# The last expert's down weights loaded and used in two halves of output columns, with the first layer tile's later low quarters moved behind the normalised output

**Profile.** How to read it: one execution, slowest core, us unless ns; L and a number is a source line. 1 busy time by engine, 2 the same in 40 slices (tenths; PEclk the granted TensorE clock), 3 DMA queues, 4 the chain that set the end, 5 groups by cost and what they waited for, 6 DMA issues and landing times.

```text
span 2230.9 us, 29423 instructions
## 1 busy us (share of the span) xinstructions
PE 1921.5 (86%) x12583; PEld 1414.6 (63%) x12583; DVE 1065.3 (48%) x1267; ACT 685.8 (31%) x777; POOL 37.2 (2%) x25
## 2 busy tenths in 40 slices
PE   9999766667666666666899999999999999999998
PEld 7775222222222222222588899998888889999888
DVE  5763000000000000000487777887777767887776
ACT  4543000000000000000344447454444444845344
POOL 0100000000000000000000001000000000200000
PEclk9999888887887887888999999999999999999999
DMA  9789999999999999999855755555575565545554
GB/s 370 266 342 418 429 429 430 432 431 429 430 429 430 432 431 430 432 431 432 319 189 154 218 174 190 170 206 188 145 229 189 154 205 180 192 170 202 188 153 135
DMA packets 224329, 658.15 MB, mean 295 GB/s; under 512 B 5428, under 2 KB 120548, under 8 KB 207332
## 3 DMA queue, kind: packets, MB, share of 16 engines
q1 hardware_dynamic: 224228, 656.67, 76.2%
HBM read 655.60 MB, written 1.05 MB: 294 GB/s over the span
## 4 chain that ended last, share of the span: by engine, by line
PE 61%; DMA 36%; ACT 1%; DVE 1%; issue 0%; SPq 0%; DVEq 0%; ACTq 0%
PE psum L1325 13%; DMA ring<-in_w_down_e_dram 12%; DMA ring<-in_w_up_e_dram 11%; DMA ring<-in_w_gate_e_dram 10%; PE psum L1458 7%; PE psum L1327 7%; PE psum L1348 5%; PE psum L1349 5%; PE psum L1350 5%; PE psum L1211 4%; PE psum L1460 4%; PE psum L1233 1%; DMA ring<-in_w_ada_dram 1%; PE psum L1422 1%; DMA ring<-in_ffn_w_up_dram 1%; PE psum L1478 1%
## 5 line engine op out<-in xcount | busy, mean ns | idle before, releaser
L2458 DVE TENSOR_TENSOR ring_r<-ring,ring_r 128x2048 fp32r<-128x2048 f32 (+2 forms) x180 | 448.7, 2523 | 85.1 <-ACT ring_r L1806 84.9
L1806 ACT CAST ring_r<-ring 128x2048 fp32r<-128x2048 f32 (+2 forms) x180 | 360.4, 2041 | 301.6 <-PE psum L1460 114.6
L1211 PE MATMUL psum<-ring,work 128*32 128x512 f32 x1520 | 233.6, 762 | 127.5 <-DMA ring<-in_w_up_e_dram 94.4
L1325 PE MATMUL psum<-work_r,ring_r 128*128 128x512 f32 x1280 | 320.6, 392 | 0.0
L1348 PE MATMUL psum<-work_r,ring_r 128*128 128x256 f32 x928 | 263.9, 284 | 1.5 <-DVE ring_r L2458 1.5
L1349 PE MATMUL psum<-work_r,ring_r 128*128 128x256 f32 x928 | 262.4, 283 | 0.0
L1350 PE MATMUL psum<-work_r,ring_r 128*128 128x256 f32 x928 | 262.1, 282 | 0.0
L1325 PEld LDWEIGHTS psum<-work_r,ring_r 128*128 128x128 f32 x1280 | 230.2, 189 | 41.3
L1211 PEld LDWEIGHTS psum<-ring,work 128*32 128x32 f32 x1520 | 53.4, 134 | 260.4 <-issue 144.9
L2435 DVE TENSOR_TENSOR work<-work,psum 128x512 f32<-128x512 f32 x16 | 11.0, 688 | 415.0 <-PE psum L1211 415.0
L1327 PEld LDWEIGHTS psum<-work_r,ring_r 128*128 128x128 f32 x1280 | 174.6, 190 | 12.5
(11 more groups left out here) (345 smaller groups left out, 2195.0 us busy)
## 6 DMA issues: line engine op xcount, KB each, us to landing
ring<-in_w_down_e_dram SPq DMA_DIRECT2D x47, 2048.0 KB, 31.9
ring<-in_w_gate_e_dram SPq DMA_DIRECT2D x23, 4096.0 KB, 33.3
ring<-in_w_up_e_dram SPq DMA_DIRECT2D x22, 4096.0 KB, 36.6
ring<-in_ffn_w_up_dram SPq DMA_DIRECT2D x39, 2048.0 KB, 7.7
ring<-in_w_in_dram SPq DMA_DIRECT2D x25, 2048.0 KB, 7.9
ring<-in_ffn_w_down_dram SPq DMA_DIRECT2D x32, 1408.0 KB, 6.9
work<-in_w_down_e_dram SPq DMA_DIRECT2D x16, 2048.0 KB, 31.8
work<-in_w_up_e_dram SPq DMA_DIRECT2D x8, 4096.0 KB, 35.6
```

What stands on the lines that cost most here:

```text
L1211: mm = pe.matmul(dst[32 * g:32 * g + 32, :], xe[:, 2 * q + k, :], w[:, k, 512 * g:512 * (g + 1)], start=(q == 0 and k == 0), stop=(q == FB ...
L1325: pe.matmul(dst, w_hi[:, k, cols], h_both(k), start=(k == 0), stop=False)
L1806: act.copy(hi_unit(name, unit), raw_unit(name, unit)).then_inc(hi_ready, 1)
L2458: dve.tensor_tensor(lo_unit(name, unit), raw_unit(name, unit), hi_unit(name, unit).bitcast(F32), ALU.subtract).then_inc(lo_ready, 1)
```

**Old kernel.**

| what | value |
|---|---|
| time, median of 3 runs | 2231.35 us (2228.71 to 2232.75) |
| profiled execution, span from the first to the last instruction | 2230.9 us |
| mean granted clock | 0.935 |
| TensorE busy | 1921.5 us, 86% of the span |
| VectorE busy | 1065.3 us, 48% |
| ScalarE busy | 685.8 us, 31% |
| the chain of work that ended last | PE 61%, DMA 36%, ACT 1%, DVE 1% |
| DMA rate, mean over the span | 295 GB/s (about 430 GB/s in the expert stage) |

**Task.**

```python
def expert_choice_moe(h, w_router, w_gate, w_up, w_down):
    ...
    xe = h[b_idx, flat_idx].reshape(B, E, cap, D)
    a = jnp.einsum('becd,edf->becf', xe, w_gate)
    u = jnp.einsum('becd,edf->becf', xe, w_up)
    ye = jnp.einsum('becf,efd->becd', jax.nn.silu(a) * u, w_down)
    ye = ye * gates[..., None].astype(ye.dtype)
    out = jnp.zeros_like(h).at[b_idx, flat_idx].add(ye.reshape(B, E * cap, D).astype(h.dtype))
    return out

# end of first_block
    moe = expert_choice_moe(h, w_router[l], w_gate_e[l], w_up_e[l], w_down_e[l])
    x = x + gate_f * rmsnorm(moe, g_post_ffn[l])

# start of second_block; swiglu_ffn: a, b = split(h @ w_up); (silu(a) * b) @ w_down
    x = x + 0.5 * swiglu_ffn(rmsnorm_2(x, norm_ffn1[l]), ffn1_w_up[l], ffn1_w_down[l])
```

**Modification.** The last expert is taken out of the loops of SyncE, ScalarE and VectorE (TensorE had it apart already). Its four down tiles are loaded as eight halves: first columns 0 to 511 of all four tiles, then columns 512 to 1023. TensorE multiplies the four first halves, then combines chunks 0 to 3 and averages their squares between the second halves; the other chunks are combined after the last second half, whose sum VectorE copies in two parts. ScalarE takes the root ahead of its share of the first layer tile's high part. VectorE's second, third and fourth low quarters of the first layer tile move from ahead of the reciprocal into the loop over the pairs of output chunks, one in each of the pairs `b` = 1, 2 and 3; the two high units of `("upb", 0, 0)` on ScalarE move behind chunks 3 and 5. The wait of `keep_warm` is as it was.

```diff
--- before.py
+++ after.py
@@ -545,6 +545,8 @@
             sem("y_ready"), sem("moe_done"))
         x_moe_ready, y_high_ready, sq_added = sem("x_moe_ready"), sem("y_high_ready"), sem("sq_added")
         first_rows_loaded = sem("first_rows_loaded")
+        low_columns_loaded = ((x_loaded, 32), (router_loaded, 64), (head_loaded, 32), (misc_loaded, 48))
+        low_columns_done = shift_done
         group_done = sem("group_done")
         emptied = {"act": sem("emptied_act"), "dve": sem("emptied_dve")}
         cols_layer = sem("cols_layer")
@@ -690,7 +692,7 @@
                     sp.dma_start(gain_rows[:, 0, :], a["b_ada"][:, 2 * D:3 * D].to_broadcast([P, D])).then_inc(gain_rows_loaded, 16)
                     sp.dma_start(gain_rows[:, 1, :], a["g_post_mix"].to_broadcast([P, D])).then_inc(gain_rows_loaded, 16)
 
-            def expert_weights(e, tiles, turn):
+            def expert_weights(e, tiles, turn, last=False):
 
                 gate = a["w_gate_e"][0][bass.ds(e, 1)].rearrange("a (p k) n -> p (a k) n", p=P)
                 up = a["w_up_e"][0][bass.ds(e, 1)].rearrange("a (p k) n -> p (a k) n", p=P)
@@ -704,17 +706,31 @@
                             sp.wait_ge(tile_done[ring_plan.slot(second)], ahead)
                             w = gate if kind == "gate" else up
                             load(name, pair_view(name, 4, FF), w[:, 2 * q:2 * q + 4, :], turn)
+                    elif kind == "down" and last:
+                        s = ring_plan.slot(name)
+                        sp.wait_ge(tile_done[s], ring_plan.before(name, turn))
+                        sp.sem_inc(slot_granted, 1)
+                        sp.dma_start(slot_view(name, 4, D)[:, :, 0:512], down[:, q][:, :, 0:512]).then_inc(
+                            low_columns_loaded[q][0], 16)
                     elif kind == "down":
                         load(name, slot_view(name, 4, D), down[:, q], turn)
                     else:
                         w = gate if kind == "gate" else up
                         load(name, slot_view(name, 2, FF), w[:, 2 * q:2 * q + 2, :], turn)
+                if last:
+                    for name, _, _ in tiles:
+                        if name[0] == "down":
+                            sp.dma_start(slot_view(name, 4, D)[:, :, 512:D], down[:, name[1]][:, :, 512:D]).then_inc(
+                                loaded[ring_plan.slot(name)], 16)
 
             for e in range(AHEAD):
                 expert_weights(e, lead_tiles[3 * FB * e:3 * FB * (e + 1)], None)
-            with sp.Fori(0, TURNS) as turn:
+            with sp.Fori(0, TURNS - 1) as turn:
                 for j in range(TOGETHER):
                     expert_weights(turn * TOGETHER + (j + AHEAD), turn_tiles[3 * FB * j:3 * FB * (j + 1)], turn)
+            for j in range(TOGETHER):
+                expert_weights((TURNS - 1) * TOGETHER + (j + AHEAD), turn_tiles[3 * FB * j:3 * FB * (j + 1)], TURNS - 1,
+                               j == TOGETHER - 1)
 
             held = [None] * SPLIT_SLOTS
             for tile in layer_tiles():
@@ -1253,10 +1269,72 @@
                     pe.wait_ge(onehot_ready, 2)
                 hidden_products("up", bank[1])
                 hidden_transpose()
+
+                def down_half(q, half):
+
+                    name = ("down", q, j)
+                    if half:
+                        pe.wait_ge(loaded[ring_plan.slot(name)], ring_plan.loaded(name, turn))
+                    else:
+                        if q == 0:
+                            pe.wait_ge(hiddenT_ready, e + 1)
+                        pe.wait_ge(*low_columns_loaded[q])
+                    w = slot_view(name, 4, D)
+                    for b in range(4):
+                        mm = pe.matmul(two_banks[1][32 * b:32 * b + 32, 512 * half:512 * (half + 1)],
+                                       hiddenT[:, b, 32 * q:32 * q + 32], w[:, b, 512 * half:512 * (half + 1)],
+                                       start=(q == 0), stop=(q == FB - 1), skip_group_check=True)
+                    if half:
+                        mm.then_inc(tile_done[ring_plan.slot(name)], 1)
+                    elif q == FB - 1:
+                        mm.then_inc(low_columns_done, 1)
+
+                def combine(c):
+
+                    mm = pe.matmul(moe_acc[:, c, :], y_part[:, P * c:P * (c + 1)], gT_, start=False, stop=True,
+                                   skip_group_check=True)
+                    if c % 2:
+                        mm.then_inc(moe_done, 1)
+
+                def moe_square(c):
+
+                    return pe.matmul(bank[0][:, 0:S], mean_d[:].broadcast_to([P, P]), h[:, c, :], start=(c == 0),
+                                     stop=(c == KD - 1))
+
+                if last:
+                    for q in range(FB):
+                        down_half(q, 0)
+                        if q < FB - 1:
+                            warm(8, 1)
+                    warm(2, 1)
+                    down_half(0, 1)
+                    pe.wait_ge(y_ready, e + 2)
+                    for c in range(4):
+                        combine(c)
+                    down_half(1, 1)
+                    pe.wait_ge(sq_added, 1)
+                    moe_square(0)
+                    moe_square(1)
+                    warm(3, 1)
+                    down_half(2, 1)
+                    warm(9, 1)
+                    down_half(3, 1)
+                    warm(2, 1)
+                    pe.wait_ge(y_high_ready, e + 2)
+                    combine(4)
+                    combine(5)
+                    pe.wait_ge(y_high_ready, e + 3)
+                    combine(6)
+                    combine(7)
+                    for c in (4, 5, 6, 7):
+                        if c % 2 == 0:
+                            pe.wait_ge(sq_ready, c // 2 + 1)
+                        mm = moe_square(c)
+                    mm.then_inc(ms_done, 1)
+                    return
+
                 for q in range(FB):
                     down_products(q)
-                    if last:
-                        warm((5, 7, 10, 2)[q], 0)
 
                 for c in range(KD):
                     if c == 0:
@@ -1275,14 +1353,6 @@
                     expert(turn * TOGETHER + (j + AHEAD), j + AHEAD, turn)
             for j in range(TOGETHER):
                 expert((TURNS - 1) * TOGETHER + (j + AHEAD), j + AHEAD, TURNS - 1, j == TOGETHER - 1)
-
-            for c, first in ((0, True), (1, False), (4, False), (5, False), (6, False), (7, False)):
-                if c == 0:
-                    pe.wait_ge(sq_added, 1)
-                elif c in (4, 6):
-                    pe.wait_ge(sq_ready, c // 2 + 1)
-                mm = pe.matmul(bank[0][:, 0:S], mean_d[:].broadcast_to([P, P]), h[:, c, :], start=first, stop=(c == KD - 1))
-            mm.then_inc(ms_done, 1)
 
             def keep_warm(dst, w, n):
 
@@ -1773,7 +1843,13 @@
             act.sem_inc(gT_ready, 1)
 
 
-            def expert(e, j, turn):
+            def moe_squares(bs):
+
+                for b in bs:
+                    act.wait_ge(moe_done, 4 * (E - 1) + b + 1)
+                    act.activation(h[:, 2 * b:2 * b + 2, :], moe_acc[:, 2 * b:2 * b + 2, :], ACT.Square).then_inc(sq_ready, 1)
+
+            def expert(e, j, turn, last=False):
                 act.wait_ge(gT_done, e + 1)
                 act.copy(gT_, bank[3][:, 0:S]).then_inc(gT_ready, 1)
                 name = ("gate", FB - 1, j)
@@ -1782,14 +1858,22 @@
                 act.wait_ge(hiddenT_done, e + 1)
                 act.copy(hT_, bank[2]).then_inc(hiddenT_ready, 1)
                 name = ("down", FB - 1, j)
+                if last:
+                    act.activation(table[:], mean_d[:], ACT.Sqrt)
+                    act.wait_ge(low_columns_done, 2)
+                    act.copy(y_part[:, 0:512], bank[2]).then_inc(y_ready, 1)
+                    moe_squares(range(4))
+                    return
                 act.wait_ge(tile_done[ring_plan.slot(name)], ring_plan.done(name, turn))
                 act.copy(y_part[:, 0:512], bank[2]).then_inc(y_ready, 1)
 
             for e in range(AHEAD):
                 expert(e, e, 0)
-            with act.Fori(0, TURNS) as turn:
+            with act.Fori(0, TURNS - 1) as turn:
                 for j in range(TOGETHER):
                     expert(turn * TOGETHER + (j + AHEAD), j + AHEAD, turn)
+            for j in range(TOGETHER):
+                expert((TURNS - 1) * TOGETHER + (j + AHEAD), j + AHEAD, TURNS - 1, j == TOGETHER - 1)
 
             def split(name, turn, units=None):
 
@@ -1805,18 +1889,14 @@
                 for unit in units or range(dict(splits.tiles)[name]):
                     act.copy(hi_unit(name, unit), raw_unit(name, unit)).then_inc(hi_ready, 1)
 
-            act.activation(table[:], mean_d[:], ACT.Sqrt)
-            for b in range(4):
-                act.wait_ge(moe_done, 4 * (E - 1) + b + 1)
```

(36 more changed lines are left out.)

**Forecast.** It took the last expert's weights, with saturated DMA engines, as the bound. Layer products 5.1 us later, about 1.1 us won back, gave +4.0 us; with 1.5 us for the clock +5.5 us: 2236.9 us, range 2231.5 to 2241.5.

**After the run.** The edit cost 0.54% of the run time.

The changed kernel takes 2243.16 us (median of 5 runs, 2241.24 to 2243.61) against 2229.15 us before (5 runs): a ratio of 1.0054, 95% interval 1.0043 to 1.0064, which is 12.0 us of slowdown (9.6 to 14.3). The span of the profiled execution is 2240.7 us, 9.8 us more than before; single executions of the kernel before differ by as much as 4 us (2228.71 to 2232.75). The two profiles reach the last expert's down products at almost the same time (1072.25 us before, 1072.60 after), so the times of this stage can be compared directly.

A forecast was written before the change was run, and what follows sets the result against it.

The forecast's parts named there:

- The shorter tail behind the last weights: Last expert, from last half's landing to reciprocal: less work remains, so the reciprocal comes about 3.8 us sooner after the landing.
- Rows of 2 KB: Last expert's down halves: read at 387 GB/s like the layer tiles, so 8.39 MB take about 2 us longer.
- The wait for the second quarter: Ahead of the first layer tile: warming waits for the quarter, about 6.2 us after the reciprocal; layer products 5.1 us later.
- The clock: TensorE, idle some 8 us before the 28 warming products, then runs at a lower clock level: 1.5 us charged.
- VectorE's loop over the pairs of output chunks: Rival in the lowered-wait experiment: the longer loop paces the layer products; less than 3 us gained; no chance given.

The follow-up runs named there:

- the kernel without the fillers: The changed kernel without the unused warming products among the last expert's down products; those ahead of the first layer tile stay, with their wait: 2237.22 us, 1.0029 to before.

**Why the prediction was right in its direction and too small.**

The prediction forecast a slowdown of 5.5 us, to 2236.9 us, with 2241.5 us as the upper end. Measured were 2243.16 us, 0.54% or 12.0 us slower, above that end. The direction and one of two mechanisms, the later second quarter, were right; the other mechanism was missed.

**The main cause, in two parts of about equal size.** First, the warming products that the change places between the last expert's down products take TensorE's time when the weights are already there. They make up 9.5 us of the chain of waits between 1072.6 and 1092.5 us, in which no DMA stands. Without them ScalarE's root of the norm started 6.95 us sooner, and the kernel was 1.0029 times the time before instead of 1.0054. Second, 28 further warming products wait for the second low quarter of the first layer tile, which the change moved behind the second pair of output chunks: TensorE idles 8.03 us, and the products then take 5.54 instead of 3.70 us, at a granted clock of 0.50 for the most part. With that wait lowered to the first quarter, the next tile's products started 6.7 us sooner. With both undone the kernel took 2230.66 us, the time of before (1.0000, interval 0.9990 to 1.0009). From the last expert's first down product to the products of the layer's second tile the stage grew by 11.2 us, from 41.4 to 52.6: 6.9 and 6.7 us of loss, against 2.2 us by which it is shorter than before with both undone. Of these 2.2 only 1.1 belong to the change: counted from the landing of the last up tile, the stage took 48.7 us before and 47.6 with both undone.

**The shorter tail behind the last weights: right mechanism, wrong starting point.** The prediction let the tail start when the last half lands and put the reciprocal's end near 1093.9 us, 1.8 us sooner than before. It ended at 1100.12, 4.46 us later than before and 6.2 us later than forecast. The tail did get shorter, nearly by the 3.8 us of the forecast: from the start of the last down products to the reciprocal's end it was 11.14 us before (1084.52 to 1095.66) and 7.62 after (1092.50 to 1100.12). But the landing was no longer the bound. This is the step that failed: the prediction took over the bound of before, the DMA, and put the warming products between the halves at nothing, without adding up TensorE's work in the new order. TensorE came to the last half at 1092.50, where the forecast had it land near 1086.5. With the 6.2 us the forecast of 5.5 becomes 11.7, against 12.0 measured. The diff showed `warm(8, 1)` three times, and the warming products had a row of their own in the timeline of before, for `warm(5, 0)`:

```profile
1074.11 1.38 PE L843 MATMUL psum<-ident 128*128 128x128 f32 x10
```

Five such products are 10 records and took 1.38 us. Eight are 16 records, about 2 us, and the half tile's products take about 1 us more: 3 us a half, against 2.7 us in which a half of 1.05 MB arrives at 387 GB/s.

**Rows of 2 KB: right, but off the path.** The prediction charged 2 us for the halves' lower rate. The rate did fall, to 383 to 390 GB/s from 419 to 434. In the kernel without the fillers, where the landing is the bound again, the last half landed 21.65 us after the last up tile (1063.84 to 1085.49), against 19.58 us for the last whole tile before (1064.94 to 1084.52): 2.1 us, as charged. In the change itself TensorE came to the halves later still, so this cost nothing there. The Trainium skill, in "Perfetto Trace Analysis", section "DMA Optimizations", says that splitting a DMA may let some of the work start sooner, and that larger transfers use the bandwidth better. The runs agree with both, and give their sizes here: the landing of the same bytes takes 2.1 us, or 11%, longer, the tail behind it is 3.5 us shorter, and what is left of this, 1.1 us of the stage with both losses undone, no run showed in the time.

**The wait for the second quarter: right.** The prediction put the quarter about 6.2 us behind the reciprocal (5.8 measured: 1100.12 to 1105.90), TensorE's idle time at 8 us (8.03) and the waits won back in the layer products at 1.1 us (from the first of them to the next tile's it was 14.95 us before and 13.87 after). With the reordering of the low quarters alone, whole down tiles as before, the kernel took 2238.2 us, 0.36% more: the loss needs no halves.

**The clock: right.** The prediction charged 1.5 us; the 28 products took 5.54 us behind 8.03 us of idle time and 3.69 us when they ran right behind the mean products, so 1.85 us. In two other kernels with such a wait, of 8.04 us, they took 5.63 (without the fillers) and 4.88 us (the reordering of the low quarters alone), so the 1.5 us lie within what was measured, 1.2 to 1.9. The granted clock was 0.51 and 0.50 in the two windows from 1100 to 1110 us, the 1.2 GHz level. The Trainium skill, in "TensorE: Matmul & The Clock Gate", section "What's actually happening", says that the clock falls to half when the engine has been idle and comes back with sustained work; the trace agrees.

**VectorE's loop over the pairs of output chunks was not the cause.** The change puts two more quarters of 1.22 us into the loop, the second and the third; the fourth stood in it before. Yet from the reciprocal's end to the last low chunk it needed 14.0 us before (1095.66 to 1109.67) and 14.1 after (1100.12 to 1114.19), because the quarters fill time in which VectorE had waited for ScalarE's high parts: 2.1 us of such waits stood in the loop before and 0.4 after. Lowering the wait alone brought the next tile's products 6.7 us forward, which a loop at its limit would not have allowed.

What is left open: the lowered wait gained 6.7 us in the stage of its profile, but 4.2 us in the times. In that profile the last up tile of the experts had landed 4.7 us later than in the profile of the change, which takes most of the gain back; whether this is chance or comes from the edit is not shown.

**What to carry to other kernels.**

When a load is cut so that work can start sooner, add up the engine's instructions in the new order beside the landings: warming products that filled waits before are on the path as soon as the waits are gone. When a producer is moved later, look for every wait on its semaphore, those of work whose result nobody uses too; a wait that was satisfied early for other reasons can become the longest of the stage. A wait ahead of warming products is the worst place, since the idle time takes the clock that they were to keep.

**What the runs showed of the hardware that was not expected.**

The clock held without the fillers: with TensorE busy 3.4 to 3.8 us of every 5, in bursts with waits of 1.2 and 1.6 us between, the granted clock stayed at 1.00 from 1070 to 1085 us. And the DMA engines ran dry when TensorE fell behind, since the first layer tile reuses a down tile's slot: with its issue at 1084.60 instead of 1074.54 us the rate fell to 229 GB/s for 5 us. Without the fillers it was issued at 1078.78 us, and the rate stayed at 386 GB/s.
